# PEER routing stage: three of eight outer products made by ScalarE, and the head sum done with an identity weight followed by transposes

## The edit

Heads 2, 5 and 7 have their outer product made by ScalarE, as 16 activations of 128x128 with a scale per partition; the others stay on VectorE. All masks stay on VectorE. `ebuf` has three buffers in place of two. The head sum now has the identity as the stationary operand and 512 columns of `cm` as the moving one (32 matmuls in place of 128); its four banks are copied to a bf16 tile `csum` by ScalarE, transposed by TensorE in 16 chunks into `pct`, and copied to `ctb` by ScalarE in two copies of 1024 columns. To make room in PSUM, `psq` and `pss` have one buffer each in place of two.

```diff
+ACT_HEADS = (2, 5, 7)
...
-            psq = [PS(f"psq{i}", [128, 512], F32) for i in range(2)]
-            pss = [PS(f"pss{i}", [128, 512], F32) for i in range(2)]
+            psq = [PS(f"psq{i}", [128, 512], F32) for i in range(1)] * 2
+            pss = [PS(f"pss{i}", [128, 512], F32) for i in range(1)] * 2
...
-            ebuf = [T(f"ebuf{i}", [128, 2048], F32) for i in range(2)]
+            ebuf = [T(f"ebuf{i}", [128, 2048], F32) for i in range(3)]
+            csum = T("csum", [128, 2048], BF16)
...
+            pct = PS("pct", [128, 2048], BF16)
...
                         for h in range(8):
-                            k_ = (q8 * 8 + h) % 2
-                            P.op('dve', lambda e, h=h, k_=k_: e.tensor_tensor(
-                                out=ebuf[k_][:].rearrange("p (a b) -> p a b", a=16),
-                                in0=E12[:, 2 * h, q8 * 16:(q8 + 1) * 16].unsqueeze(2).to_broadcast([128, 16, 128]),
-                                in1=E12[:, 2 * h + 1, :].unsqueeze(1).to_broadcast([128, 16, 128]), op=ALU.mult),
-                                 reads=['E12'], writes=[f'ebuf{k_}'])
+                            k_ = (q8 * 8 + h) % 3
+                            if h in ACT_HEADS:
+                                for il in range(16):
+                                    i1c = q8 * 16 + il
+                                    P.op('act', lambda e, h=h, k_=k_, il=il, i1c=i1c: e.activation(
+                                        out=ebuf[k_][:, il * 128:(il + 1) * 128], in_=E12[:, 2 * h + 1, :], func=AF.Copy,
+                                        scale=E12[:, 2 * h, i1c:i1c + 1]),
+                                         reads=['E12'], writes=[f'ebuf{k_}'])
+                            else:
+                                P.op('dve', lambda e, h=h, k_=k_: e.tensor_tensor(
+                                    out=ebuf[k_][:].rearrange("p (a b) -> p a b", a=16),
...
                             P.op('dve', lambda e, h=h, k_=k_: e.scalar_tensor_tensor(
                                 out=cm[cs_][h][:], in0=ebuf[k_][:], scalar=st5[:, 48 + h:49 + h], in1=ebuf[k_][:],
                                 op0=ALU.is_ge, op1=ALU.mult),
                                  reads=[f'ebuf{k_}', 'st5g'], writes=[f'cm{cs_}_{h}'])
+                        for jb in range(4):
+                            for h in range(8):
+                                P.op('pe', lambda e, jb=jb, h=h: e.matmul(
+                                    pacc[jb][:], lhsT=ident, rhs=cm[cs_][h][:, jb * 512:(jb + 1) * 512],
+                                    start=(h == 0), stop=(h == 7)),
+                                     reads=[f'cm{cs_}_{h}', 'cst'], writes=[f'pacc{jb}'])
+                            P.op('act', lambda e, jb=jb: e.activation(out=csum[:, jb * 512:(jb + 1) * 512], in_=pacc[jb][:],
+                                                                      func=AF.Copy),
+                                 reads=[f'pacc{jb}'], writes=[f'csum{jb}'])
                         for c in range(16):
-                            for h in range(8):
-                                P.op('pe', lambda e, c=c, h=h: e.matmul(
-                                    pacc[c // 4][:, (c % 4) * 128:(c % 4 + 1) * 128],
-                                    lhsT=cm[cs_][h][:, c * 128:(c + 1) * 128], rhs=ident,
-                                    start=(h == 0), stop=(h == 7)),
-                                     reads=[f'cm{cs_}_{h}', 'cst'], writes=[f'pacc{c // 4}'])
-                        for b4 in range(4):
-                            P.op('act', lambda e, b4=b4: e.activation(
-                                out=ctb[cs_][:, b4 * 4:(b4 + 1) * 4, :].rearrange("p a n -> p (a n)"),
-                                in_=pacc[b4][:], func=AF.Copy),
-                                 reads=[f'pacc{b4}'], writes=[f'ctb{cs_}'])
+                            P.op('pe', lambda e, c=c: e.transpose(out=pct[:, c * 128:(c + 1) * 128],
+                                                                  in_=csum[:, c * 128:(c + 1) * 128], identity=ident),
+                                 reads=[f'csum{c // 4}', 'cst'], writes=[f'pct{c // 8}'])
+                        for b2 in range(2):
+                            P.op('act', lambda e, b2=b2: e.activation(
+                                out=ctb[cs_][:, b2 * 8:(b2 + 1) * 8, :].rearrange("p a n -> p (a n)"),
+                                in_=pct[:, b2 * 1024:(b2 + 1) * 1024], func=AF.Copy),
+                                 reads=[f'pct{b2}'], writes=[f'ctb{cs_}'])
```

More of the change, by code:

```diff
@@ L833, in build_program @@
                                 rhs=hn2T[:, c, tg * 512:(tg + 1) * 512], start=(c == 0), stop=(c == 7)),
-                                 reads=[wqp_r, 'hn2T'], writes=[f'psq{b}'])
+                                 reads=[wqp_r, 'hn2T'], writes=['psq0'])
                         P.op('act', lambda e, qi=qi, b=b: e.activation(out=qpT[:, qi, :], in_=psq[b][:], func=AF.Copy),
-                             reads=[f'psq{b}'], writes=[f'qpT{qi}'])
+                             reads=['psq0'], writes=[f'qpT{qi}'])
                 for bb in range(4):
@@ L845, in build_program @@
                                 rhs=kkT[:, qi, :], start=True, stop=True),
-                                 reads=[f'qpT{qi}', 'kkT'], writes=[f'pss{b}'])
+                                 reads=[f'qpT{qi}', 'kkT'], writes=['pss0'])
                         P.op('act', lambda e, g4=g4, b=b: e.activation(
                             out=S[:, g4 * 4:(g4 + 1) * 4, :].rearrange("p a n -> p (a n)"), in_=pss[b][:], func=AF.Copy),
-                             reads=[f'pss{b}'], writes=['S'])
+                             reads=['pss0'], writes=['S'])
                     for qi in range(16):
@@ L908, in build_program @@
                         for h in range(8):
-                            k_ = (q8 * 8 + h) % 2
-                            P.op('dve', lambda e, h=h, k_=k_: e.tensor_tensor(
-                                out=ebuf[k_][:].rearrange("p (a b) -> p a b", a=16),
-                                in0=E12[:, 2 * h, q8 * 16:(q8 + 1) * 16].unsqueeze(2).to_broadcast([128, 16, 128]),
-                                in1=E12[:, 2 * h + 1, :].unsqueeze(1).to_broadcast([128, 16, 128]), op=ALU.mult),
-                                 reads=['E12'], writes=[f'ebuf{k_}'])
+                            k_ = (q8 * 8 + h) % 3
[9 more added lines that the diff above has]
+                                    out=ebuf[k_][:].rearrange("p (a b) -> p a b", a=16),
+                                    in0=E12[:, 2 * h, q8 * 16:(q8 + 1) * 16].unsqueeze(2).to_broadcast([128, 16, 128]),
+                                    in1=E12[:, 2 * h + 1, :].unsqueeze(1).to_broadcast([128, 16, 128]), op=ALU.mult),
+                                     reads=['E12'], writes=[f'ebuf{k_}'])
                             P.op('dve', lambda e, h=h, k_=k_: e.scalar_tensor_tensor(
```

## What the kernel has to compute

```python
s1 = einsum('blhd,hnd->blhn', q[..., 0, :], k1)
s2 = einsum('blhd,hnd->blhn', q[..., 1, :], k2)
v1, i1 = top_k(s1, 16); v2, i2 = top_k(s2, 16)
best, pos = top_k(v1[..., :, None] + v2[..., None, :], 16)   # over the 256 pairs
gate = softmax(best)                                          # per head
act  = gelu(x @ u[e].T)                                       # the chosen experts
out  = sum(gate * act * v[e])                                 # over heads and choices
```

## The kernel as it stood

| | before |
|---|---|
| time, median of 2 runs | 16819.05 us (16789.9 to 16848.2) |
| profiled execution: time / span of the slowest core | 16690.3 / 16688.8 us |
| VectorE busy over the span | 11260.2 us (67%) |
| ScalarE busy | 5598.1 us (34%) |
| TensorE busy | 8362.1 us (50%) |
| first and last outer product of the routing stage | 7906.0 and 13903.9 us |
| granted TensorE clock from 9000 to 10000 us | 0.60 of full speed |
| busy from 9000 to 10000 us, VectorE / TensorE / ScalarE | 828.62 / 258.76 / 82.72 us |

### Its profile

One profiled execution on the slowest core, in us unless ns is written; L12 is line 12 of the kernel. 1 busy time (PEld: TensorE's weight loads), 2 busy tenths in 40 slices (PEclk: granted clock), 3 DMA queues, 4 the chain that ended last, 5 costly groups with the idle time before them and its releaser, 6 DMA issues. The chain is left out here.

```text
span 16688.8 us, 161578 instructions; the slowest of 8 cores (16629.3 to 16688.8 us)
## 1 busy us (share of the span) xinstructions
PE 8362.1 (50%) x42137; PEld 3498.1 (21%) x42636; DVE 11260.2 (67%) x13981; ACT 5598.1 (34%) x11160; POOL 655.1 (4%) x231
## 2 busy tenths in 40 slices
PE   3333448878788786333222222222222225888887
PEld 1111112212222121111222222212122222222222
DVE  1111128788787886443888788878878886666666
ACT  2222239999999997112000000000000000111111
POOL 0000000000000000221000000000000000000000
PEclk7766669989999998666565565566565567999899
DMA  2111120000000001222000000010010002212121
GB/s 58 46 47 46 47 68 1 1 21 1 21 1 1 21 1 36 81 102 68 12 13 12 29 13 12 12 31 12 11 31 12 12 12 86 78 74 76 70 77 74
DMA packets 551165, 594.34 MB, mean 36 GB/s; under 512 B 407808, under 2 KB 408064, under 8 KB 547072
## 3 DMA queue, kind: packets, MB, share of 16 engines
q1 hardware_dynamic: 550272, 583.97, 10.9%
HBM read 466.21 MB, written 117.70 MB: 35 GB/s over the span
## 5 line engine op out<-in xcount | busy, mean ns | idle before, releaser
L166 PE MATMUL ps_pacc<-g_cst,p_cm 128*128 128x128 bf16 x16384 | 1356.6, 251 | 4445.3 <-DVE p_cm L166 4444.6
L166 DVE SCALAR_TENSOR_TENSOR p_cm<-p_ebuf,p_st 128x2048 bf16<-128x2048 f32 x1024 | 2408.5, 2352 | 182.0 <-DVE p_ebuf L166 140.4
L166 DVE TENSOR_TENSOR p_ebuf<-p_E 128x2048 f32<-128x2048 f32 x1024 | 2339.5, 2285 | 120.6 <-ACT p_E L166 120.6
L166 PEld LDWEIGHTS ps_pacc<-g_cst,p_cm 128*128 128x128 bf16 x16384 | 1220.1, 115 | 4581.8 <-issue 4580.8
L166 ACT ACTIVATE p_sp<-p_e 128x512 bf16<-128x512 f32 x2592 | 2130.3, 822 | 9.5 <-DVE p_e L166 8.2
L166 ACT ACTIVATE p_e<-ps_Z 128x512 f32<-128x512 f32 x2592 | 2039.3, 787 | 124.1 <-PE ps_Z L166 123.6
L166 ACT ACTIVATE p_er<-ps_RA 128x512 f32<-128x512 f32 x2592 | 2028.0, 782 | 6.8 <-PE ps_RA L166 6.4
L166 ACT ACTIVATE p_ctb<-ps_pacc 128x512 bf16<-128x512 f32 x512 | 305.8, 597 | 4701.5 <-PE ps_pacc L166 4687.3
L166 DVE TENSOR_TENSOR p_wt<-p_e,p_er 128x512 bf16<-128x512 f32 x2592 | 1786.2, 689 | 137.0 <-PE ps_RA L166 17.7
L166 DVE TENSOR_TENSOR p_oacc<-ps_pso,p_oacc 128x512 f32<-128x512 f32 x2048 | 1337.9, 688 | 254.0 <-PE ps_pso L166 242.2
L166 PE MATMUL ps_pso<-p_vbb,p_coefT 128*128 128x512 bf16 x4011 | 1224.1, 392 | 427.8 <-DVE p_oacc L166 399.4
(11 more groups left out here) (112 smaller groups left out, 7177.6 us busy)
## 6 DMA issues: line engine op xcount, KB each, us to landing
p_xin<-hall SPq DMA_DIRECT2D x129, 512.0 KB, 3.8
ct_scr<-p_ctb SPq DMA_DIRECT2D x128, 512.0 KB, 3.8
p_uf<-peer_u SPq DMA_DIRECT2D x64, 1024.0 KB, 7.0
p_vf<-peer_v SPq DMA_DIRECT2D x64, 1024.0 KB, 9.1
p_ctg<-ct_scr SPq DMA_DIRECT2D x64, 1024.0 KB, 5.0
w4s<-w_gate SPq DMA_DIRECT2D x16, 2048.0 KB, 8.0
w5s<-peer_wq SPq DMA_DIRECT2D x16, 2048.0 KB, 7.9
kT_scr<-p_kTb SPq DMA_DIRECT2D x129, 128.0 KB, 2.0
```

What stands on the lines that cost most here:

```text
L166: getattr(eng, name)(*a, **k).then_inc(it[2], 1)
```

## Forecast, written ahead of the run

VectorE bounds the routing stage at 37.8 us a piece; the ring through ScalarE makes it 40.5. Seven pieces lose 19 us, the first gains 6.2, other costs 3: 16 a block, some 260 over 16 blocks, 17080 us (16830 to 17400).

## On the chip

New time over old: 1.016, so slower.

The changed kernel takes 16967.38 us (median of 11 runs, 16943.63 to 17041.88). The kernel before, run beside it, takes 16697.36 us (10 runs, 16656.99 to 16848.2). The ratio is 1.016, 95% interval 1.0132 to 1.0188: the change made the kernel 270 us slower, clear of the noise and under 2%.

The account below looks back on a forecast made before the run.

Parts of the forecast that it names:

- 2.7 us lost in each of 112 pieces: Routing stage: seven pieces of a block take 40.5 us each, 2.7 more than before; 19 us a block.
- What is taken off VectorE: Routing stage: three of eight outer products leave VectorE, 3/8 of 2339.5, 877 us or 6.9 us a piece.
- The cost of a head on ScalarE: Outer product on ScalarE: 16 activations that write one buffer and wait for each other, 7.79 us a head.
- The way out that I named: Activation with a scale takes 0.3 us, not 0.4; saves 1.6 at head 2, 1 at head 7: some 16790 us.
- The ring through ScalarE: Last mask to next piece's head 2: matmuls 7.2, copies 0.7 and 2.2, head 7.8; mask at 18.1 us, VectorE's work 9.2.
- The 1 us at head 7: Head 7's buffer is free when mask 4 ends; its 7.8 us on ScalarE outlast VectorE's work by 1 us.
- The first piece of a block: Routing stage: the first piece of each block has no copies ahead of it and gains 6.2 us.
- The rest: Per block: single PSUM buffers and the longer tail cost 3 us.
- The strongest case for a time over 2% slower: TensorE's bursts stay at 1.2 GHz: 25 matmuls take 10.7 us, 3.5 more in 112 pieces, 17470 us; over 2% slower: 0.38.

## Review

### Why the prediction was right

The main cause of the outcome: ScalarE works in program order, and the outer product of head 2 stood behind the six copies (four `csum`, two `ctb`) that drain the former piece. VectorE ran out of work each time and waited 1158 us in all for `ebuf`, more than the 877 us of outer products taken off it. With nothing moved but those 16 activations, ahead of the copies, the kernel took 15957 us in place of 16967, and the wait fell to 143.5 us.

Point by point:

- **The outcome.** The forecast was 17080 us with a range of 16830 to 17400, made against a time before of 16819. Measured were 16967 against 16697. The forecast rise of some 260 us was one of 270; the absolute number is 113 us too high mainly because the time before settled 122 us lower with more runs. The rise was forecast as 2.7 us lost in each of 112 pieces, 6.2 gained in each of 16 and 48 of other cost. The traces have 2.9 us lost, 6.2 gained and 53 more of waiting for the scores, 279 us, and the stage grew by 285.
- **What is taken off VectorE.** I put it at 3/8 of the outer products, 877 us; 2339.5 - 1462.3 = 877.2 were measured. Counted without the overlap of a mask with the product behind it, VectorE's busy time fell by 858.
- **The cost of a head on ScalarE.** I took it from 16 exponentials that also wait for each other, 7.79 us. Measured: 7.79 to 7.81 us, 401 ns for one activation. The way out that I named, an activation of 0.3 us, did not come about: scaling by a value per partition costs as much as the exponential with a bias per partition (401 and 400 ns). I had priced that way out at 1.6 us a head, as if the waits between the activations stayed; without them a head became 3.0 us shorter.
- **The ring through ScalarE.** This is the path from the last mask of a piece (mask 7) over TensorE's burst of 25 matmuls, ScalarE's copies and head 2 to mask 2 of the next piece. From the start of the burst I summed 7.2 us of matmuls, 0.7 and 2.2 us of copies and 7.8 us of head 2. I put mask 2 at 18.1 us (these terms make 17.9) and the piece at 40.5. In the trace the burst starts 2.5 us after mask 7, at 9073.4, and mask 2 at 9091.42, 18.0 us later; the piece takes 40.7. The last `csum` copy started 7.55 us into the burst, where I had 7.2, and it and the `ctb` copies held ScalarE for 2.54 us (9080.92 to 9083.46), where I had 2.9. The sum is the same 10.1, by luck: two errors of 0.35 us cancel. That copies and head 2 stay in this order on the engine is what the timeline shows. The Trainium skill, page Perfetto Trace Analysis, section Tensor Engine Instruction (MATMUL, LD_WEIGHTS), says so as a rule: ScalarE, VectorE and GpSimd are strict first in, first out. The trace agrees: ScalarE idled 2.82 and 1.13 us between `csum` copies, while head 2's inputs were ready and its buffer was free since mask 7.
- **The 1 us at head 7.** Its buffer is free only when mask 4 is done. VectorE waits 1.09 us there in each piece after the change, and still 1.08 us with head 2 moved ahead.
- **The first piece of a block.** It has no copies ahead of it and was to gain 6.2 us. From its first outer product to its burst it took 38.05 us before (9441.35 to 9479.40) and takes 31.83 after (9041.54 to 9073.37): 6.2 us less.
- **The rest.** Single buffers for `psq` and `pss` and a longer tail were put at 3 us a block, 48 in all. With the new head sum and the single buffers, and all heads on VectorE, the kernel took 16745 us against 16686, 59 us more (46 without its one long run).
- **The clock.** The strongest case for a time over 2% slower, all 25 matmuls of a burst at 1.2 GHz, did not come about. In the burst from 9073.37 us the granted clock was 0.52 of full speed up to 9077.4 us and 1.00 from there to 9082. The weight loads of the next burst are 0.43 us apart at first, and 13 then take 2.69 us, 0.21 us each.

The head sum's new form is not what made the kernel slower: with three heads on ScalarE, single buffers and the old sum it took 16925 us, close to the 16967 of the whole change.

A second cause lies inside the first. The helper tracks a buffer of `ebuf` as one thing, so each activation waits for the one before, though they write different columns. With those waits gone and the order as changed, a head took 4.8 us in place of 7.8 and the kernel 16449 us, 1.3% faster than before. The two remedies were not tried together.

### What to carry to other kernels

Before moving work to an engine with idle time, write down what will stand ahead of it in that engine's order and what those instructions wait for: ScalarE was busy for 82.72 of 1000 us in this stage before the change, and the move still lost time, because the work stood behind copies that wait for the end of the former piece. The test is a sum over one period, from the last result that releases the copies to the first use of the moved work, set against the work that the engine which needs the result has in hand meanwhile (here 18.0 us from the burst to mask 2, against 9.3 of products and masks on VectorE). Work that depends on nothing recent belongs ahead of the drain of the former piece, and many small writes to one buffer should be tracked each by itself.

### What the runs showed of the hardware

- An activation of 128x128 f32 with a scale per partition took 401 ns, and a run of 16 that wait for each other 7.81 us, one each (7.81 - 0.40) / 15 = 0.494 us. Without these waits one took 387 ns and 16 took 4.78 us, one each 0.293 us: here a wait for the own engine's last write cost 0.2 us per activation, two thirds on top of its 0.293. The Trainium skill, page ScalarE: Activation LUTs, section What ACT_TABLE_LOAD costs, puts an activation with a bias read from one value per partition at 280 ns + 0.833 ns per column, and the overlap of activations back to back at about 93 ns. For 128 columns that is an estimate of 387 ns. The runs without waits, whose one such operand is the scale, agree with both (387 ns, and 387 - 293 = 94 ns).
- TensorE came to the bursts at 9073.37 and 9113.80 us after single matmuls 2 to 5 us apart and ran some 4 us of them at the spacing of 1.2 GHz (0.43 us for 512 columns), the rest at that of 2.4 GHz (0.21 us). In the query projection of the changed kernel, where the copy of the one `psq` buffer leaves TensorE idle for 0.84 us between groups of 8 matmuls, some groups ran at the low level throughout. TensorE's timeline, changed kernel:

```profile
9397.24 1.89 PE L167 MATMUL ps_psq<-g_hn2T,w5b 128*128 128x512 bf16 x8 [0.84 <-ACT p_qpT L167]
9402.55 3.57 PE L167 MATMUL ps_psq<-g_hn2T,w5b 128*128 128x512 bf16 x8 [3.43 <-POOL w5b L167]
...
9411.37 3.57 PE L167 MATMUL ps_psq<-g_hn2T,w5b 128*128 128x512 bf16 x8 [0.84 <-ACT p_qpT L167]
```

The granted clock was 1.00 from 9391.7 to 9399.2 us, where a group took 1.89 us. It was 0.50 from 9402 to 9415, after TensorE had idled 3.43 us for its weights, and three groups took 3.57 us each. Whether the pauses of 0.84 us kept it low is not shown. Before the change, with two buffers and no such pauses, a stretch of the same work also started at the low level: the clock was 0.50 from 9361 to 9365 us, and the 32 matmuls took 10.39 us. TensorE's timeline, kernel before:

```profile
9361.52 10.39 PE L166 MATMUL ps_psq<-g_hn2T,w5b 128*128 128x512 bf16 x32 [5.62 <-POOL w5b L166]
```
